# Loading the last stage's weights inside the attention loop, into space that the loop has finished reading

### What does this kernel compute?

```python
h = rmsnorm(x, norm_gain); proj = h @ w_in
q_lat, kv_lat, k_rope, q_s, k_s, v_s, gate = split(proj)
o_a = mla_group(q_lat, kv_lat, k_rope, ...)       # causal attention, 8 heads, 8192 keys
o_b = swa_group(q_s, k_s, v_s, positions, rel_bias, sinks)  # window of 128, with a bias
y = concatenate([o_a, o_b]) * silu(gate)
out = rmsnorm(x + y @ w_out, final_norm)
```

### Which lines change?

The stage's weights are loaded and cast inside the loop, from the point where head 7 (n_ov = 7) begins: 24 pieces (16 of 128x896, 8 of 128x1024) through three staging buffers, each cast by GpSimd. W3, WO and the staging buffers lie in the slabs of QT that belong to heads 0 to 6. Every DMA and every cast of the 24 is recorded as a writer of all seven slabs. The bias split moves from GpSimd to VectorE. The last stage's tiles are laid out anew, with one output buffer ob in place of two.

```diff
+        W3 = SB("w3", [128, 8, 1792], BF16, QT0)
+        WO = SB("wo", [128, 8, 1024], BF16, QT0 + 8 * 1792 * 2)
+        WSTG0 = QT0 + 8 * 1792 * 2 + 8 * 1024 * 2
+        WSTG = [SB("wstg%d" % i, [128, 1024], F32, WSTG0 + i * 4096) for i in range(3)]
+        bWSTG = [Buf("wstg%d" % i) for i in range(3)]
+        W3END = WSTG0 + 3 * 4096
+        bW3 = Buf("w3")
+        n_ov = min(8, -(-(W3END - QT0) // (TO * 2)))
+        def load_p3_weights():
+            dead = [bQT[hh] for hh in range(n_ov)]
+            jobs = []
+            for kc in range(NKC):
+                jobs.append((w3_in[kc * 128:(kc + 1) * 128, 0:896], W3[:, kc, 0:896], G1[:, kc:kc + 1], 896))
+                jobs.append((w3_in[kc * 128:(kc + 1) * 128, 896:1792], W3[:, kc, 896:1792], G1[:, kc:kc + 1], 896))
+            for kc in range(NKC):
+                jobs.append((wo_in[kc * 128:(kc + 1) * 128, :], WO[:, kc, :], None, 1024))
+            for n, (src, dst, gain, ncol) in enumerate(jobs):
+                i = n % 3
+                P.dma(lambda e, src=src, i=i, ncol=ncol: e.dma_start(out=WSTG[i][:, 0:ncol], in_=src), writes=[bWSTG[i]] + dead)
+                if gain is None:
+                    P.op("pool", lambda e, dst=dst, i=i, ncol=ncol: e.tensor_copy(out=dst, in_=WSTG[i][:, 0:ncol]), reads=[bWSTG[i]], writes=[bW3] + dead)
+                else:
+                    P.op("pool", lambda e, dst=dst, i=i, ncol=ncol, gain=gain: e.tensor_scalar(out=dst, in0=WSTG[i][:, 0:ncol], scalar1=gain, scalar2=None, op0=ALU.mult),
+                         reads=[bWSTG[i], bC], writes=[bW3] + dead)
...
         for idx, (h, j, kb) in enumerate(steps):
+            if h == n_ov and j == 0 and kb == 0:
+                load_p3_weights()
...
-        for kc in range(NKC):
-            i = kc % 2
-            P.dma(lambda e, kc=kc, i=i: e.dma_start(out=STG3[i][:], in_=w3_in[kc * 128:(kc + 1) * 128, :]), writes=[bSTG3[i]])
-            if kc % 2 == 0:
-                P.op("dve", lambda e, kc=kc, i=i: e.tensor_scalar(out=W3[:, kc, :], in0=STG3[i][:], scalar1=G1[:, kc:kc + 1], scalar2=None, op0=ALU.mult),
-                     reads=[bSTG3[i], bC], writes=[bW3])
...
-                P.op("pool", lambda e, k=k, src=src: e.tensor_copy(out=BHLT[:, k, :], in_=src), reads=[bBIAS], writes=[bBHL])
-                P.op("pool", lambda e, k=k, src=src: e.tensor_tensor(out=BDT[:], in0=src, in1=BHLT[:, k, :], op=ALU.subtract), reads=[bBIAS, bBHL], writes=[bBHL])
-                P.op("pool", lambda e, k=k: e.tensor_copy(out=BHLT[:, 4 + k, :], in_=BDT[:]), reads=[bBHL], writes=[bBHL])
+                P.op("dve", lambda e, k=k, src=src: e.tensor_copy(out=BHLT[:, k, :], in_=src), reads=[bBIAS], writes=[bBHL])
+                P.op("dve", lambda e, k=k, src=src: e.tensor_tensor(out=BDT[:], in0=src, in1=BHLT[:, k, :], op=ALU.subtract), reads=[bBIAS, bBHL], writes=[bBHL])
+                P.op("dve", lambda e, k=k: e.tensor_copy(out=BHLT[:, 4 + k, :], in_=BDT[:]), reads=[bBHL], writes=[bBHL])
         P.barrier()
-        P.op("pool", lambda e: e.tensor_copy(out=BHL[:], in_=BHLT[:]), reads=[bBHL], writes=[bBHL])
+        P.op("dve", lambda e: e.tensor_copy(out=BHL[:], in_=BHLT[:]), reads=[bBHL], writes=[bBHL])
```

More of the change, by code:

```diff
@@ L550, in build @@
                  reads=[bBW, bBIAS], writes=[bBIAS])
+        W3 = SB("w3", [128, 8, 1792], BF16, QT0)
[4 more added lines that the diff above has]
+        W3END = WSTG0 + 3 * 4096
+        assert W3END <= SBUF_END
+        bW3 = Buf("w3")
[16 more added lines that the diff above has]
+                         reads=[bWSTG[i], bC], writes=[bW3] + dead)
         steps = [(h, j, kb) for h in range(8) for j in range(NSL) for kb in range(8 * j + 8)]
@@ L608, in build @@
                      reads=[PB[ob], bRC], writes=[bYT[j]])
+        if n_ov >= 8:
+            load_p3_weights()
         P.barrier()
@@ L613, in build @@
             return nc
-        p3 = Arena(W0 + 4 * TO * 2, SBUF_END)
-        W3 = p3.get("w3", [128, 8, 1792], BF16)
-        WO = p3.get("wo", [128, 8, 1024], BF16)
+        p3 = Arena(W0 + 4 * TO * 2, QT0)
+        p3b = Arena(WSTG0, SBUF_END)
         xt3_off = p3.p
@@ L625, in build @@
         bXT3 = Buf("xt3")
-        QS = p3.get("qs", [128, 4, 512], BF16); bQS = Buf("qs")
-        KS = p3.get("ks", [128, 640], BF16); bKS = Buf("ks")
-        VS = p3.get("vs", [128, 5, 2, 128], BF16); bVS = Buf("vs")
+        QS = p3b.get("qs", [128, 4, 512], BF16); bQS = Buf("qs")
+        KS = p3b.get("ks", [128, 640], BF16); bKS = Buf("ks")
+        VS = p3b.get("vs", [128, 5, 2, 128], BF16); bVS = Buf("vs")
         PTS = [[p3.get("pts%d_%d" % (p_, i), [128, 512], BF16) for i in range(2)] for p_ in range(2)]
@@ L631, in build @@
         RCS = [p3.get("rcs%d" % p_, [128, 512], F32) for p_ in range(2)]; bRCS = [Buf("rcs0"), Buf("rcs1")]
-        YS = p3.get("ys", [128, 4, 512], BF16); bYS = Buf("ys")
+        YS = p3b.get("ys", [128, 4, 512], BF16); bYS = Buf("ys")
         SGs = [p3.get("sg%d" % i, [128, 8, 512], BF16) for i in range(2)]; bSGs = [Buf("sg0"), Buf("sg1")]
         XO = [p3.get("xo%d" % i, [128, 1024], F32) for i in range(2)]; bXO = [Buf("xo0"), Buf("xo1")]
-        RR = p3.get("rr", [128, 1024], F32); bRR = Buf("rr")
+        RR = p3b.get("rr", [128, 1024], F32); bRR = Buf("rr")
@@ L636, in build @@
         JNK = SB("jnk", [128, 1024], BF16, gt1_off); bJNK = bGT1[0]
[L637 to L642, removed]
+        ONEC = p3b.get("onec", [128, 1], F32)
@@ L643, in build @@
+        OB1 = p3b.get("ob", [128, 1024], F32); OB = [OB1, OB1]; bOB1 = Buf("ob"); bOB = [bOB1, bOB1]
+        SS4 = p3b.get("ss4", [128, 4], F32); bSS4 = Buf("ss4")
+        BHLT = SB("bhlt", [128, 8, 512], BF16, xt3_off)
+        BDT = SB("bdt", [128, 512], F32, xt3_off + 8192)
         BHL = SB("bhl", [128, 8, 512], BF16, BIAS0)
         bBHL = Buf("bhl")
-        bW3 = Buf("w3")
-        for kc in range(NKC):
-            i = kc % 2
-            P.dma(lambda e, kc=kc, i=i: e.dma_start(out=STG3[i][:], in_=w3_in[kc * 128:(kc + 1) * 128, :]), writes=[bSTG3[i]])
-            if kc % 2 == 0:
-                P.op("dve", lambda e, kc=kc, i=i: e.tensor_scalar(out=W3[:, kc, :], in0=STG3[i][:], scalar1=G1[:, kc:kc + 1], scalar2=None, op0=ALU.mult),
-                     reads=[bSTG3[i], bC], writes=[bW3])
-            else:
-                P.op("act", lambda e, kc=kc, i=i: e.activation(out=W3[:, kc, :], in_=STG3[i][:], func=AF.Copy, scale=G1[:, kc:kc + 1]),
-                     reads=[bSTG3[i], bC], writes=[bW3])
@@ L656, in build @@
[L656 to L662, removed]
```

### What does the profiler show before the change?

The page is one execution under the profiler, slowest core; times in us unless marked ns, Lnnn a source line. Parts: engine busy times, 40 slices in busy tenths (PEclk is TensorE's granted clock), DMA queues, the critical chain, the costliest instruction groups (busy, mean ns, idle before and its releaser), DMA issues.

```text
span 3007.4 us, 34615 instructions; the slowest of 8 cores (2993.5 to 3007.4 us)
## 1 busy us (share of the span) xinstructions
PE 2103.2 (70%) x8608; PEld 747.0 (25%) x8608; DVE 1400.7 (47%) x1823; ACT 1773.1 (59%) x3168; POOL 324.8 (11%) x222
## 2 busy tenths in 40 slices
PE   0066645637877889899898989899067677667675
PEld 0022312212222223232232323232022222223231
DVE  2645457657457354353645354453134334344343
ACT  0144433315765879889797979799245444444442
POOL 0000000009999400000000000000100000000000
PEclk9988877767887999999999999999588888888897
DMA  2244241020000000000000000000520121122112
GB/s 82 63 140 153 99 140 56 28 58 1 1 1 1 1 1 1 1 1 1 1 1 1 1 1 1 1 1 1 189 77 29 63 91 42 63 77 70 49 56 77
DMA packets 52285, 129.64 MB, mean 43 GB/s; under 512 B 3712, under 2 KB 6016, under 8 KB 51968
## 3 DMA queue, kind: packets, MB, share of 16 engines
q1 hardware_dynamic: 52096, 127.43, 12.6%
HBM read 110.64 MB, written 16.78 MB: 42 GB/s over the span
## 4 chain that ended last, share of the span: by engine, by line
PE 52%; DVE 15%; ACT 15%; issue 9%; DMA 7%; DVEq 0%; ACTq 0%; SPq 0%; POOL 0%; POOLq 0%
PE psx L602 18%; PE psx L577 15%; ACT ht L394 4%; PE psx L399 4%; PE psx L681 3%; DVE pt L600 3%; PE psx L418 3%; ACT pt L597 3%; DMA xt<-xT_own 3%; PE psx L774 2%; DVE kt L563 2%; DVE rc L605 2%; PE psx L741 2%; DMA stg<-w 1%; ACT jnk L778 1%
## 5 line engine op out<-in xcount | busy, mean ns | idle before, releaser
L597 ACT ACTIVATE pt<-psx 128x512 bf16<-128x512 f32 x2304 | 1160.9, 725 | 303.9 <-PE psx L577 289.1
L602 PE MATMUL psx<-pt,vp 128*128 128x512 bf16 x2304 | 907.2, 394 | 78.7 <-DVE pt L600 76.6
L577 PE MATMUL psx<-qt,kt 96*128 96x512 bf16 x2304 | 913.9, 397 | 0.0
L602 PEld LDWEIGHTS psx<-pt,vp 128*128 128x128 bf16 x2304 | 228.1, 99 | 739.5 <-issue 691.3
L600 DVE TENSOR_TENSOR pt<-pt,maskt 128x512 bf16<-128x512 bf16 x512 | 296.3, 596 | 233.3 <-ACT pt L597 213.0
L399 PE MATMUL psx<-ht,ones 128*128 128x512 bf16 (+1 forms) x320 | 115.2, 540 | 391.9 <-ACT ht L394 390.9
L563 DVE CAST kt<-psx 64x512 bf16<-64x512 f32 x128 | 81.9, 677 | 414.9 <-PE psx L561 414.6
L405 DVE TENSOR_TENSOR ht<-xt,rs 128x4096 bf16<-128x4096 f32 (+1 forms) x32 | 150.2, 4692 | 255.1 <-PE psx L418 87.1
L577 PEld LDWEIGHTS psx<-qt,kt 96*128 96x128 bf16 x2304 | 229.0, 99 | 112.5 <-issue 37.2
L681 PE MATMUL psx<-ht,w 128*128 128x512 bf16 (+1 forms) x896 | 234.5, 419 | 7.5 <-DVE ht L405 7.5
L605 DVE RECIPROCAL rc<-psx 64x512 f32<-64x512 f32 x64 | 214.7, 3355 | 53.3 <-PE psx L602 51.4
(11 more groups left out here) (121 smaller groups left out, 1815.1 us busy)
## 6 DMA issues: line engine op xcount, KB each, us to landing
xt<-xT_full SPq DMA_DIRECT2D x16, 2048.0 KB, 8.6
xt<-xT_own SPq DMA_DIRECT2D x8, 2560.0 KB, 10.7
xt<-xT_own SPq DMA_DIRECT2D x8, 2048.0 KB, 7.7
xo<-x_own SPq DMA_DIRECT2D x32, 512.0 KB, 4.2
out<-ob SPq DMA_DIRECT2D x32, 512.0 KB, 2.9
stg<-w SPq DMA_DIRECT2D x8, 896.0 KB, 5.0
mstg<-masks SPq DMA_DIRECT2D x16, 256.0 KB, 2.6
stg<-wo SPq DMA_DIRECT2D x8, 512.0 KB, 4.1
```

What stands on the lines that cost most here:

```text
L577: P.op("pe", lambda e: e.matmul(bank(sb), lhsT=KT[0:96, kb * 128:(kb + 1) * 128], rhs=QT[0:96, h, j * 512:(j + 1) * 512], start=True, stop ...
L597: P.op("act", lambda e: e.activation(out=PT[sb][:], in_=bank(sb), func=AF.Exp), reads=[PB[sb]], writes=[bPT[sb]])
L602: P.op("pe", lambda e: e.matmul(bank(ob), lhsT=VP[:, kb, :], rhs=PT[sb][:], start=(kb == 0), stop=(kb == last)), reads=[bVPg[kb // 8], bPT ...
```

### How fast was the old version?

| what | value |
| --- | --- |
| two timed runs | 3011.0 and 3108.45 us, median 3059.72 us |
| the profiled execution | 3009.32 us; span of its slowest core 3007.4 us |
| busy: PE, ACT, DVE, POOL | 70%, 59%, 47%, 11% of the span |
| exponentials of the loop (L597) | 2304, busy 1160.9 us, idle before them 303.9 us |
| DMA, 896 KB piece of w3 / 512 KB piece of wo | 5.0 / 4.1 us from issue to landing |
| store of 512 KB of the output | 2.9 us |

### What did the forecast say?

The prediction took the weight load between attention loop and last stage, with TensorE idle, to lie wholly on the path. It summed 3009 - 45 (stretch given back) + 8 (head 7 slowed) = 2972 us, range 2952 to 3004.

### Did it help?

The edit saved 1.5% of the run time.

The kernel after takes 2967.37 us (median of 11 runs, lowest 2960.8) against 3011.93 us (median of 10) in the same session; the ratio is 0.9848, with a 95% interval of 0.9836 to 0.986. The medians count every run, while the ratio leaves out those in which a whole die's cores ran longer at a lower clock (3006 us and above after the change). By the ratio the kernel is 1.5% faster, some 46 us; the two medians lie 44.6 us apart.

The account below looks back on a forecast made before the run.

Parts of the forecast that it names:

- The stretch at the loop's end: Between attention loop and last stage: 55 us with TensorE idle, all on the path; moving the weight load gives back 45 us.
- The part that the prediction left there: Between loop and last stage: twelve split operations on VectorE, 7 us, and the copy with two barriers, 3 us: 10 us.
- The 24 serial pairs: Under head 7: DMAs of about 3.5 us, GpSimd operations of 1.4 us, 120 us in all, ending before the loop does.
- Head 7 is charged 8 us: In the last attention head: GpSimd, busy about 34 of 120 us, slows the head's work by 8 us.
- The one output buffer costs nothing: In the last stage: the single ob buffer adds no time, since a store lands in 2.9 us.
- The strongest way to the other side: Under head 7: serial pairs take 8 us each, outlast the head by 40 us, slow its masks by 20; about 3025 us.

### Why was the prediction right?

The main cause of the gain: the load of the weights left the stretch between the attention loop and the last stage, where TensorE ran nothing, and went under the last attention head, where it ends before the head does. From the loop's last reciprocal to the last stage's first square it took 70.5 us before and 22.7 after, 47.8 us less (means of the cores), while the spans fell by 45.9 us.

- *The stretch at the loop's end is all on the path, and gives back 45 us.* Right; it gave back 47.8. The part that the prediction left there, the bias split on VectorE, was put at 10 us and took 9 by the chain of waits. The prediction's premise that nothing but the weight load ran there is not quite so: GpSimd was busy for 14.6 of the 55 us, mostly with the bias split, but the load hid all of it except the final copy. That the load is what held the stretch is shown from both sides: with the split alone moved to VectorE and the load left in place, the stretch kept its length (71.0 us) and the kernel its time (ratio 0.9995, interval 0.9954 to 1.0035); with the load moved and the split put back on GpSimd it fell to 29.9 us. So the load's move is worth about 40 us and the split's 7, and the split's only once the load no longer hides it.
- *The 24 serial pairs take 120 us and end before the loop does.* Right in what follows, short in size: they took 138 us, mostly because the scaling of 128x896 took 2.52 us on GpSimd and not the 1.4 us that the prediction drew from a cast. The excess cost nothing at the loop's end, since the load was over 35 us before the loop. That these 35 us are what makes it free was shown by holding the first transfer back until tile 4 of the head was done: the same load then outlasted the loop, the stretch was 73.7 us and the kernel no faster than before the change (ratio 1.0026, interval 1.0009 to 1.0042).
- *Head 7 is charged 8 us for GpSimd's work.* This is the term that was mis-sized: the head lost 2.2 us (166.8 to 169.0). The prediction started from what masks took beside the bias build, where operations with two tensor inputs make up 87% of GpSimd's busy time, and went by GpSimd's share of the time; how the 8 us come out of that it does not say. The share isn't the measure. In the heads under the bias build and in head 7 alike, the head grew by what its mask multiplies took above 0.425 us: on core 0 33.2 us of mask time in head 1, which lasted 32 us longer than the next ones, and 2.8 us in head 7, which lasted 2.5 us longer than before the change. With the scaling rewritten with two tensor inputs, 1.7 us long in place of 2.5, GpSimd was busy for 36 us under head 7 in place of 49, and yet the masks of a core lost 7.2 to 8.6 us and the head 6.9.
- *The one output buffer costs nothing.* Not run alone, but the trace of the kernel after bears it out: on every core all 32 writes of the buffer waited last for ScalarE's statistic, none for the store of the tile before, which landed in 2.9 us (5.5 at most), while the writes lie 9.5 us apart or more. Whether the rest of the new layout costs anything stays open: the stretch from the first square to the end went from 827.6 to 829.5 us, and was between 826.0 and 831.8 in the kernels that were run with it.

Both errors made the forecast late: with the head charged 6 us too much and the seam's gain put 3 us too low, the sum gave a gain of 37 us where the spans fell by 45.9. That the forecast is only 5 us above the 2967.37 us measured is partly luck, since the sum started from 3009 us and the median before in the same session was 3011.93.

The strongest way to the other side was put as serial pairs of 8 us that outlast head 7 by 40 us and slow its masks by 20, 3025 us in all. It did not come about: a pair took about 6 us with a scaling and 5 with a cast. (24 pairs of 8 us are 192 us, which outlast the measured head by some 25 us and not by 40.) The run with the load held back made the load outlast the loop all the same and took 3019.47 us, but that this is near 3025 is chance: the load outlasted the loop by 51 us, and the head lost 1.3.

### What carries over to other kernels?

Work that sits alone between two stages is worth its full length when it is moved under a stage that is bound elsewhere, provided that it ends before that stage does: compare the length of the moved chain, with each DMA, its wait and its cast in series if the dependencies are recorded so, with what is left of the host stage, and count the slack. Price the host's loss by the operations that the moved work stretches, one by one, and not by the engine's busy share. Here 49 us of GpSimd work cost the head 2.2 us in one form, and 36 us cost it 6.9 in another. To shift a load's start, change what its first transfer waits for; its place in the program does nothing on a queue that is otherwise empty. Moved five query tiles on in the program, the load began at the same place, 1.8 us before the last reciprocal of head 6; made to wait for a later tile's result as well, it began 84 us behind it.

### What did the runs show of the hardware that was not expected?

How long a mask multiply on VectorE (bfloat16, two tensor inputs, 0.425 us alone) is stretched beside GpSimd depends on the form of GpSimd's operation. For every mask that began inside one of the load's operations, over the eight cores of the kernel after and of the four other kernels that load inside the loop (the split back on GpSimd, the scaling with two inputs, the load moved in the program, the load held back), I counted those longer than 0.5 us by how far into GpSimd's operation they began:

```
GpSimd's operation, its length            begun within      masks   stretched   they end, after its start
cast, one input, 1.04 us                  0 to 0.8 us          55      54       1.3 to 1.4 us
two tensor inputs, 1.68 us                0 to 1.2 us          49      49       2.0 to 2.1 us
                                          1.4 to 1.8 us         5       0
one tensor and a scalar, 2.52 us          0 to 0.8 us         112      73       1.3 to 1.5 us
                                          0.8 us and later    290       0
```

The ends are the means of 0.2 us bins in which most were stretched. Less the mask's own 0.425 us, a mask is let go about 0.9 us into a cast of 1.04, 1.6 us into a two-input operation of 1.68, but about 0.9 us into a scaling of 2.52. The scaling by a scalar took longer than the two-input form (2.52 us against 1.68 for the same 128x896 elements) and yet hindered VectorE less. GpSimd's ends in a profile are rough, but this difference of length is real for whoever waits: the load took 138 to 139 us in the kernel after and 122 to 126 with the two-input form, about 16 times the 0.84 us less. What the masks did is measured on VectorE. Why a scaling lets a mask go long before its end no run here shows.

The Trainium skill, page "SBUF — State Buffer", section "Who interferes with whom", says that a VectorE instruction with two SBUF inputs contends with a GpSimd instruction that reads SBUF. Of VectorE's 2-port modes it says that whoever issues first gets the shared pair of ports for the whole instruction while the other fully blocks; for two SBUF inputs, the case of the masks, it does not say how long. Masks beside the cast and the two-input form were held as if the pair were kept for the whole instruction, to within 0.2 us. Beside the scaling they were not, for 290 of 290 masks that began later than 0.8 us into it ran at their full rate, and here the measurement decides.
